# First stage of a two-layer diffusion block: which operand of the modulation product stands still in TensorE, and in which order its four quarters come

### What does this kernel compute?

```python
c_act, cc_act = jax.nn.silu(c), jax.nn.silu(c_ctx)
mod = (c_act @ mod_w[0] + mod_b[0])[:, None, :]          # mod_w[0]: 2048 x 12288
sh1, sc1, g1, sh2, sc2, g2 = jnp.split(mod, 6, axis=-1)
h_lat = rms_norm(x, norm_mix_g[0]) * (1 + sc1) + sh1
mod_c = cc_act @ mod_w[0] + mod_b[0]                      # csh1, csc1 are used
h_ctx = rms_norm(ctx, norm_mix_g[0]) * (1 + csc1) + csh1
# h_lat @ attn_w_in and h_ctx @ attn_w_in[:, 2048:] follow
# used by the second layer only:
hid = jnp.sin(fr2 * (jnp.sin(fr1 * (feats @ w1 + b1)) @ w2 + b2))
h = (hid @ w3).reshape(n_tok, 2, D_MODEL) * decay
h = h * lax.rsqrt(jnp.sum(h * h, axis=0, keepdims=True) + EPS)
hf = jnp.fft.rfft(h, n=2 * n_tok, axis=0)
```

### What was edited?

A slab that TensorE takes is now the stationary operand, in eight blocks of 128x128, and the two silu columns are the moving one; the sums of a block come as two columns of 128 partitions, which is how they are used. TensorE takes nine slabs of a quarter and VectorE seven; VectorE's accumulators are added up by 16 more products, with a column of ones, into the same sums. The transposes, the rows and the reductions at the end of a quarter are gone. The quarters come in the order 0, 2, 1, 3: shift and scale of the first 1,024 features, then of the others. The squares of all tokens are summed in the first two quarters, the factors are spread at the start of the third, and the first half of the features is normalised, modulated and split under the third and fourth; the second half comes after the fourth, the context's under the first projection. Buffers are laid out anew so that early ones share room with the weight splits, and two `spec` buffers stand where one did. The diff, cut to its core (what a reader of the kernel above can supply is left out):

```diff
-PE_SLABS = (1, 3, 5, 7, 9, 11, 13, 14)
+START_ORDER = (0, 2, 1, 3)
+DVE_SLABS = (1, 3, 5, 7, 9, 11, 12)
...
+            acc_even = sb("acc_even", [P, 2, SLAB], scope=s)
+            sb("lat_first_half", [P, KB // 2, 2 * TOK], scope=s)
+            sum_sq = sb("sum_sq", [P, 4, 2 * TOK], scope=s)
...
+        with ExitStack() as early:
+            s = early
+            sb("weights_and_lat", [P, 2 * RING * UNIT_KB * UNIT_COLS + KB * 2 * TOK], scope=s)
+            sb("alt_first_half", [P, KB // 2, 2 * TOK], scope=s)
+            spec = sb("spec", [P, 2, 4, 512], scope=s)
+        w_hi = sb("w_hi", [P, RING, UNIT_KB, UNIT_COLS], F32R)
+        w_lo = sb("w_lo", [P, RING, UNIT_KB, UNIT_COLS], F32R)
...
+            return raw[:, j].rearrange("p k n -> p (k n)") if j < RING else slab[:, j - RING]
+        def start_used(q_, j):
+            return start_free[j % START_RING], 2 * q_ + j // START_RING + 2
...
+        def start_chunk(w, c):
+            return (hm, sq)[c // 2][:, c % 2] if w == 0 else xc[:, 4 * c:4 * c + 4, :]
+        def start_piece(w, p):
+            return start_chunk(w, p // 2)[:, p % 2 * 2:p % 2 * 2 + 2, :]
+        def dve_start_normalise(e, w, c):
+            f = token_factors[:, w * TOK:(w + 1) * TOK].rearrange("p (a t) -> p a t", a=1).to_broadcast([P, 4, TOK])
+            src = (x, xc)[w][:, 4 * c:4 * c + 4, :]
+            e.tensor_tensor(start_chunk(w, c), src, f, ALU.mult).then_inc(start_normed[w], 1)
+        def act_start_hi(e, w, p):
+            e.wait_ge(start_normed[w], p // 2 + 1)
+            e.wait_ge(start_gains, 1 + p // 4)
+            if p == 4:
+                e.wait_ge(taps_mm, 8)
+                e.wait_ge(spec_mm, 32)
+                e.wait_ge(square_sums, 8)
+                if w == 1:
+                    for o in range(2):
+                        e.wait_ge(spec_stored[o], 4 * 16)
+            h, shift_ap = start_piece(w, p), (mod, mod_ctx)[w]
+            for kk in range(2):
+                kb = 2 * p + kk
+                ins = e.activation(h[:, kk], h[:, kk], ACT.Identity, bias=shift_ap[:, kb:kb + 1],
+                                   scale=gain[:, w * KB + kb:w * KB + kb + 1])
+            ins.then_inc(start_modulated[w], 1)
+            e.wait_ge(start_modulated[w], p + 1)
+            e.activation((lat, alt)[w][:, 2 * p:2 * p + 2, 0:TOK], h, ACT.Copy).then_inc(start_hi[w], 1)
+        def dve_start_lo(e, w, p):
+            e.wait_ge(start_hi[w], p + 1)
+            dst = (lat, alt)[w][:, 2 * p:2 * p + 2, :]
+            e.tensor_tensor(dst[:, :, TOK:2 * TOK], start_piece(w, p), dst[:, :, 0:TOK].bitcast(F32),
+                            ALU.subtract).then_inc(start_ready[w], 1)
...
+            FILTER_AT = {(0, 0): 0, (0, 10): 1, (1, 12): 2, (2, 8): 3}
+            for q_ in range(4):
+                for j in range(16):
+                    e.wait_ge(start_free[j % START_RING], 2 * q_ + j // START_RING + 1)
+                    col = START_ORDER[q_] * SLAB
+                    e.dma_start(start_slot(j), a["mod_w"][0, j * P:(j + 1) * P, col:col + SLAB]
+                                ).then_inc(start_landed[j % START_RING], 16)
+                    if (q_, j) == (0, 1):
+                        e.dma_start(const[:], a["const"]).then_inc(in_const, 16)
+                        e.dma_start(fwd0[:], a["fwd"]).then_inc(in_fwd0, 16)
+                    if (q_, j) in FILTER_AT:
+                        filter_chunk(FILTER_AT[q_, j])
+                    if q_ == 0 and j in (2, 4, 6, 8):
+                        c = j // 2 - 1
+                        e.dma_start(x[:, 4 * c:4 * c + 4, :], a["x"][:, 4 * c:4 * c + 4, :]).then_inc(in_x[c], 16)
+                    if q_ == 1 and j in (1, 3, 5, 7):
+                        c = j // 2
+                        e.dma_start(xc[:, 4 * c:4 * c + 4, :], a["ctx"][:, 4 * c:4 * c + 4, :]).then_inc(in_ctx[c], 16)
...
+            for j in range(8, 12):
+                e.wait_ge(*start_used(3, j))
             sp_iter(e, T_Q0, a["attn_w_in"], 0, 0, 0, None)
...
-            def pe_slab(c, r):
-                j = PE_SLABS[r]
-                e.wait_ge(start_landed[j % START_RING], 16 * (2 * c + j // START_RING + 1))
+            def pe_slab(q_, j):
+                e.wait_ge(start_landed[j % START_RING], 16 * (2 * q_ + j // START_RING + 1))
                 pair = silu[:].rearrange("p (w k) -> p w k", w=2)[:, :, j]
-                for b in range(2):
-                    mm = e.matmul(ps[0:2, 4 + b, :], pair, start_slot(j)[:, b * 512:(b + 1) * 512],
-                                  start=(r == 0), stop=(r == len(PE_SLABS) - 1))
+                for b in range(half):
+                    at = 2 * (half * (q_ % 2) + b)
+                    mm = e.matmul(ps[:, 4 + q_ // 2, at:at + 2], start_slot(j)[:, b * P:(b + 1) * P], pair,
+                                  start=(q_ % 2 == 0 and j == 0 and b == 0), stop=(q_ % 2 == 1 and j == 15 and b == half - 1))
                 mm.then_inc(start_free[j % START_RING], 1)
...
+            def pe_start_close(q_):
+                e.wait_ge(*start_used(q_, DVE_SLABS[-1]))
+                for w in range(2):
+                    for b in range(half):
+                        at = 2 * (half * (q_ % 2) + b) + w
+                        e.matmul(ps[:, 4 + q_ // 2, at:at + 1], (acc_even, acc)[q_ % 2][:, w, b * P:(b + 1) * P],
+                                 ones[:, 0:1], start=False, stop=False)
...
+            def pe_taps(f):
+                c, o = f // 2, f % 2
+                if o == 0:
+                    e.wait_ge(in_w3[c % 2], 16 * (c // 2 + 1))
+                if f:
+                    e.wait_ge(taps_plain, f)
+                for tb in range(2):
+                    mm = e.matmul(ps[:, tb, :], hid_2[:, tb * P:(tb + 1) * P], w3[:, c % 2, o, :], start=True, stop=True)
+                mm.then_inc(taps_mm, 1)
+            def pe_spectrum(f, i):
+                if f or i >= 2:
+                    e.wait_ge(spec_copied, 4 * f + i - 1)
+                e.matmul(ps[:, 2 + i % 2, :], fwd0[:, i * P:(i + 1) * P], taps[:, f % 2, SIDE[i], :],
+                         start=True, stop=True).then_inc(spec_mm, 1)
+            def pe_filter(f):
+                e.wait_ge(taps_ready, f + 1)
+                if f:
+                    e.wait_ge(tap_squared, f)
+                for b in range(4):
+                    for tb in range(2):
+                        mm = e.transpose(ps[:, 6 + b // 2, (b % 2) * TOK + tb * P:(b % 2) * TOK + (tb + 1) * P],
+                                         taps[:, f % 2, tb, b * P:(b + 1) * P], ident)
+                mm.then_inc(taps_turned, 1)
+                pe_spectrum(f, 0)
+                pe_spectrum(f, 1)
...
+            for q_ in range(4):
+                if q_ == 0:
+                    e.wait_ge(silu_v, 3)
+                    pe_slab(0, 0)
+                    e.wait_ge(hid_sin, 1)
+                    e.matmul(ps[0:HID, 1, 0:TOK], f_w[:, HID:2 * HID], hid_1[:], start=True, stop=True).then_inc(hid_mm, 1)
+                    pe_slab(0, 2)
+                    e.wait_ge(hid_sin, 2)
+                    pe_taps(0)
+                    e.wait_ge(in_fwd0, 16)
+                    e.wait_ge(in_const, 16)
+                else:
+                    pe_taps(2 * q_)
+                    pe_slab(q_, 0)
+                    if q_ == 2:
+                        e.wait_ge(rs_v, 6)
+                        for b in range(4):
+                            mm = e.matmul(ps[:, 7, b * P:(b + 1) * P], tok_rs[:, b:b + 1].to_broadcast([P, P]), ident,
                                           start=True, stop=True)
...
+                        mm.then_inc(spread, 1)
+                    pe_slab(q_, 2)
+                if q_ == 2:
+                    e.wait_ge(factors_copied, 1)
+                pe_slab(q_, 4)
+                pe_filter(2 * q_)
+                pe_slab(q_, 6)
+                pe_spectrum(2 * q_, 2)
+                pe_spectrum(2 * q_, 3)
+                pe_taps(2 * q_ + 1)
+                pe_slab(q_, 8)
+                pe_slab(q_, 10)
+                pe_filter(2 * q_ + 1)
+                pe_slab(q_, 13)
+                pe_spectrum(2 * q_ + 1, 2)
+                pe_spectrum(2 * q_ + 1, 3)
+                pe_start_close(q_)
+                pe_slab(q_, 14)
+                pe_slab(q_, 15)
+                if q_ == 1:
+                    e.wait_ge(tap_squared, 4)
+                    e.wait_ge(sq_summed, 8)
+                    for c in range(4):
                         for b in range(4):
...
+                            mm = e.matmul(ps[:, 6, 4 * c + b:4 * c + b + 1], sum_sq[:, c, b * P:(b + 1) * P], ones[:, 0:1],
+                                          start=True, stop=True)
+                    mm.then_inc(square_sums, 8)
...
+            e.wait_ge(taps_plain, 8)
+            e.wait_ge(spec_copied, 32)
+            pe_iter(e, T_Q0, lat, lambda j: (start_ready[0], 2 * j + 1, 2 * j + 2))
...
+            def act_filter(f):
```

(199 more changed lines are left out.)

197 lines of the change are left out of this document (32 added, 165 removed).

### What does the profiler show before the change?

The page is one execution under the profiler, slowest core; times in us unless marked ns, Lnnn a source line. Parts: engine busy times, 40 slices in busy tenths (PEclk is TensorE's granted clock), DMA queues, the critical chain, the costliest instruction groups (busy, mean ns, idle before and its releaser), DMA issues.

```text
span 2601.3 us, 39595 instructions
## 1 busy us (share of the span) xinstructions
PE 2461.9 (95%) x13332; PEld 2070.6 (80%) x13332; DVE 1951.6 (75%) x2352; ACT 1170.5 (45%) x1611; POOL 0.2 (0%) x4
## 2 busy tenths in 40 slices
PE   6879998888999999999998999999899999999998
PEld 2248876777788888888887888888778888888887
DVE  6767777688988877877888889878786565555665
ACT  2235256535444444444446444434534444444444
POOL 0000000000000000000000000000000000000000
PEclk9989998898999999999998999999899999999999
DMA  8856865476988888888786655647696665665653
GB/s 311 299 205 229 290 189 180 150 272 236 323 307 276 289 283 281 278 273 278 270 273 236 235 197 194 235 162 239 213 341 212 189 187 187 188 190 185 188 189 124
DMA packets 441211, 610.37 MB, mean 235 GB/s; under 512 B 18875, under 2 KB 383644, under 8 KB 439068
## 3 DMA queue, kind: packets, MB, share of 16 engines
q1 hardware_dynamic: 439676, 599.98, 69.3%
q10 hardware_dynamic: 1440, 9.18, 1.0%
HBM read 596.50 MB, written 10.49 MB: 233 GB/s over the span
## 4 chain that ended last, share of the span: by engine, by line
PE 75%; DVE 9%; ACT 6%; issue 5%; DMA 5%; SPq 1%; DVEq 0%; ACTq 0%
PE ps L371 43%; PE ps L380 22%; DMA raw<-in_mlp_w 3%; PE ps L1139 2%; DVE w_lo L456 2%; PE ps L1371 2%; DVE acc L468 2%; ACT w_hi L452 2%; ACT hm L900 1%; PE ps L1361 1%; DVE sm L1803 1%; DMA raw<-in_attn_w_out 1%; PE ps L1156 1%; PE ps L442 1%; PE ps L1175 1%
## 5 line engine op out<-in xcount | busy, mean ns | idle before, releaser
L452 ACT ACTIVATE w_hi<-raw 128x1024 fp32r<-128x1024 f32 x720 | 761.5, 1060 | 1088.1 <-PE ps L380 857.9
L456 DVE TENSOR_TENSOR w_lo<-raw,w_hi 128x1024 fp32r<-128x1024 f32 x720 | 877.8, 1223 | 465.6 <-ACT w_hi L452 462.0
L371 PE MATMUL ps<-lat,w_hi 128*128 128x512 f32 x3136 | 817.3, 400 | 35.8 <-ACT w_hi L452 16.4
L371 PEld LDWEIGHTS ps<-lat,w_hi 128*128 128x128 f32 x3136 | 572.3, 191 | 148.4 <-issue 33.4
L371 PE MATMUL ps<-alt,w_hi 128*128 128x512 f32 x2624 | 675.0, 396 | 10.4 <-DVE alt L1790 6.2
L371 PEld LDWEIGHTS ps<-alt,w_hi 128*128 128x128 f32 x2624 | 476.0, 190 | 97.5 <-issue 6.6
L380 PEld LDWEIGHTS ps<-lat,w_lo 128*128 128x128 f32 x3136 | 433.7, 191 | 31.8 <-DVE w_lo L456 0.4
L380 PE MATMUL ps<-lat,w_lo 128*128 128x256 f32 x3136 | 446.1, 283 | 0.0
L380 PEld LDWEIGHTS ps<-alt,w_lo 128*128 128x128 f32 x2624 | 362.6, 191 | 28.4 <-DVE w_lo L456 2.7
L468 DVE SCALAR_TENSOR_TENSOR acc<-slab,silu,acc 128x1024 f32<-128x1024 f32 x300 | 378.6, 1279 | 8.0 <-DMA slab<-in_mod_w 7.0
L380 PE MATMUL ps<-alt,w_lo 128*128 128x256 f32 x2624 | 373.7, 283 | 1.9 <-DVE w_lo L456 1.9
(11 more groups left out here) (191 smaller groups left out, 1495.5 us busy)
## 6 DMA issues: line engine op xcount, KB each, us to landing
raw<-in_mlp_w SPq DMA_DIRECT2D x512, 512.0 KB, 3.8
slab<-in_mod_w SPq DMA_DIRECT2D x352, 512.0 KB, 6.0
raw<-in_hy_w_in SPq DMA_DIRECT2D x96, 512.0 KB, 4.4
raw<-in_attn_w_in SPq DMA_DIRECT2D x48, 512.0 KB, 4.6
raw<-in_mod_w SPq DMA_DIRECT2D x32, 512.0 KB, 6.9
raw<-in_attn_w_out SPq DMA_DIRECT2D x32, 512.0 KB, 4.6
raw<-in_hy_w_out SPq DMA_DIRECT2D x32, 512.0 KB, 5.8
spec_dram<-spec ACTq DMA_DIRECT2D x8, 1024.0 KB, 7.3
```

Source lines behind the costliest of these rows:

```text
L371: e.matmul(ps[:, bank, :], w_hi[:, n % RING, kk, fb * P:(fb + 1) * P], t[:, kb, :], start=(kb == 0), stop=False)
L452: e.activation(w_hi[:, n % RING], raw[:, n % RING], ACT.Copy).then_inc(hi_ready, 1)
L456: e.tensor_tensor(w_lo[:, n % RING], raw[:, n % RING], w_hi[:, n % RING].bitcast(F32), ALU.subtract).then_inc(split_ready, 1)
```

### How long did it take before?

| what | before |
|---|---|
| median of three timed runs (lowest, highest) | 2598.55 us (2596.71, 2601.15) |
| span of the profiled execution | 2601.3 us |
| busy in that span: PE, DVE, ACT | 95%, 75%, 45% |
| 0 to 200 us, one slab for TensorE (L1139, four instructions) | 37.9 + 28.8 us for 32 slabs |
| 0 to 200 us, one VectorE step over a slab (L1698, L1702) | 1.28 us, two of them per slab |
| 0 to 200 us, filter products on PE, eight filters (L1156, L1169, L1175) | 17.6, 9.4 and 31.7 us |
| 0 to 200 us, filter taps on DVE, eight filters (L1684, L1686, L1687) | 9.8, 5.5 and 5.5 us |
| first slab product, by the chain of waits | from 14.09 us |

### Faster or slower?

Slower: a run takes 0.70% more time than it did.

The changed kernel takes 2618.19 us (median of four runs, 2615.09 to 2621.80) where the kernel before takes 2599.40 us beside it: a ratio of 1.0070, 95% interval 1.0058 to 1.0082. Its profiled execution has a span of 2616.8 us; the forecast was 2562.

A forecast was written before the change was run, and what follows sets the result against it. The key projection's start was taken to bound the gain, with TensorE's work and its wait for VectorE setting the first stage: stage 20 us plus tail 17, about 37 us off, giving 2562 us, range 2543 to 2586.

The forecast's parts named there:

- the price of TensorE's work in the first stage: First stage, before the key projection: 0.11 us per instruction at full clock, 1.8 us per slab, 33 us per quarter on TensorE.
- The tail: From the stage's end to the key projection: half the normalisation moves under the loads, 25 us instead of 42, gain 17.
- The prices at the full clock: TensorE's quarter in the first stage: nine slabs 16 us, closing products 3.6, two filters about 13, together 33.
- the 143 us of the forecast: First stage: 36 us per quarter, with waits for VectorE's last slab; its end near 157 us, gain 20 us.
- The other side: First stage: one- and two-column products lose the clock, slab 3.6 us, quarter 50, end near 213, about 2617; slower 0.10.

### Why was the prediction wrong?

**What failed was the price of TensorE's work in the first stage: it was made at the full clock, and the clock is lost.** The forecast took 0.11 us per instruction of a product with one or two moving columns and so 1.8 us per slab of 128 rows by 1,024 columns, 36 us per quarter and a stage that ends near 157 us. At the full clock a slab does take 1.68 us. But between 14 and 213.5 us TensorE was granted 0.69 of its clock, and at 0.50, the lower level, a slab takes 3.44 us, the taps of a filter 3.71 instead of 1.93, three of the four rounds of closing products, which add up VectorE's accumulators, 4.65 to 5.07 instead of 3.46. The stage ended at 213.5, 56 us behind the forecast and 36 behind the kernel before.

**The main cause, shown: the slab and closing products stream two columns or one behind a 128x128 weight load, and TensorE loses its clock in them though it is hardly ever idle.** The comparison that shows it has the same instructions on both sides and differs in the columns they stream: with dense products of 512 columns, whose result nobody reads, added at the end of each quarter, 64 and 32 columns give 2588.7 us, a mean clock of 0.96 in the first stage and a stage of 176.4 us, two columns and one give 2637.8 us, 0.80 and 209.6 us. Of the 49 us between the medians the two traces show 34, nearly all in the stage; the other 15 lie within the spread of the executions, some 12 us for either kernel. In the narrow run TensorE waited for VectorE nowhere. That the clock and not the amount of work is the price is shown from the other side: putting 36 dense products, 31 us of work, of which some 10 fell into TensorE's pauses, into the kernel with 64 columns made it 28 us faster.

| time, us (ratio to the kernel before on the same chip) | no dense products | 36 dense products at the quarters' ends |
|---|---|---|
| 2 columns per slab product, 1 per closing product | 2618.2 (1.0070) | 2637.8 (1.0153) |
| 64 and 32 columns | 2616.5 (1.0049) | 2588.7 (0.9953) |

**Columns alone were not enough**, which I had not expected: 64 columns without dense products took 2616.5 us. There the clock stood at 1.00 until TensorE paused 3.7 us for VectorE's last slab; then it fell to 0.50 and stayed there through 28 us of work without a gap. Once wide products keep TensorE fast, it runs into that pause; in the changed kernel it is too slow to meet it (0.8 us of waits for VectorE in all). So the waits between the engines are not the changed kernel's cost, but they are what would take the clock next. That the pause takes it is read from the order of events: the dense products both filled the pause and stood among the products behind it, and no run does only one of the two.

**Streaming the slabs again gives part of it back.** With the silu pair stationary again and everything else of the change kept, the kernel took 2593.9 us, 24 less than the change, but not the 2564 that was expected from it: TensorE paused 3.1 us for VectorE's last slab and, in the first quarter, lost the clock while it stood idle; the one-column closing products behind the pause ran at 0.50, 6.99 us instead of 3.5, and the two slabs behind them at 0.54. Here it is the pause that took the clock; whether the single column kept it down is open.

**The tail was right in size, in part by luck.** With half of the normalisation under the loads, 24.3 us were forecast as 25, from the stage's end to the key projection; 41.9 before. Its 17.6 us were gained and outweighed. The forecast added 22 us for the eight units of the first projection and 3 for the second half of the features. The eight units ran without a gap; what they took above 8 x 2.79 = 22.3 us was the first of them, 4.75 us at a clock of 0.59, and not a wait for features.

**The prices at the full clock were about right too.** Nine slabs at 1.68 us and the closing products at 3.46 make 18.6 us of a quarter, where the forecast had 16 and 3.6. Whether the stage would then have taken the 143 us of the forecast isn't shown. With 64 columns and the clock mostly held it took 176.4 us, 31 of them dense products: an estimate without these is 145 us if nothing takes their place, and 162 if VectorE's last slab held TensorE for as long as the five dense products did, 4.29 us, in each quarter.

**The other side was named, and its chance misjudged.** The forecast gave as its strongest way to the slow side that such products don't hold the clock, a stage that ends near 213 us and 2617 us; 213.5 and 2618.2 came. That they agree so closely is in part luck: that reckoning had every slab at 3.6 us and the filters at the full clock, while in the trace the 36 slabs took 2.8 us on average and the filters were slowed as well, their taps to 23.0 us in all where eight at 1.93 are 15.4. It got a chance of 0.10. The one stretch of such products in the trace of before, the sums of squares, had a mean clock of 0.75, and the forecast priced its instructions at the full clock all the same. In the trace of the changed kernel the closing products of the first quarter run at 1.00 (50.09 to 53.56 us) and the two slabs behind them, with no gap between, at 0.50 (53.56 to 60.28).

The Trainium skill, page "TensorE: Matmul & The Clock Gate", section "What's actually happening", says that activity releases the throttle and that the gate follows how busy TensorE has been. The trace doesn't bear that out if busy means occupied by instructions: 198.66 of 199.49 us were, at a mean clock of 0.69. Here the measurement decides.

### What carries over to other kernels?

Price a product with few moving columns at the lower clock, 0.21 us instead of 0.105 per instruction here, unless a trace of such a stretch shows the full one without anything dense around it; and price all products behind it at that clock too, until a dense stretch has brought it back. Turning the operands of a matrix-vector product saves hardly any TensorE time here (1.68 us per 512 KB slab against 1.75) and takes the streaming that kept the clock. A busy share of 100% said nothing of the clock here: read PEclk by stretch and the time of a known product beside it, in the kernel before as well, before work is put on an engine that looks idle.

### What did the runs show of the hardware that was not expected?

- Columns can come free: a slab of 16 instructions takes 1.68 us with 2 columns and 1.73 with 64, at the full clock.
- The same products can stand at either level: 64-column slab products ran at 1.00 from 35 to 39 us, behind taps at the full clock, and at 0.50 from 65 to 76 us, behind taps at the lower one, in the same kernel. In the changed kernel the clock came back during a filter's products with the transform, of 512 columns each: a slab takes 3.44 us ahead of them and 1.68 behind.
- A pause can take the clock before the work behind it starts: with the slabs streaming, TensorE idle from 43.5 us stood at 0.50 from 46.00 us, and the closing products began at 46.58.
- Single products of 480 columns between slabs with two columns stood at 1.00 with them from 31.54 to 51 us, but they did not bring the clock back once it was lost: 1.81 and 3.21 us, in turns, from 60 to 80 us at 0.50.
